# A quarter of the cache pages issued from the ScalarE queue instead of SyncE's

## The chip, the cores and the metric
One NeuronCore of one Trainium2 chip runs the whole program. The metric is the device time of one execution in microseconds; before the change it is 1716.66 us, the median of three runs (1715.72 to 1717.36).

## The reference, cut to what matters
One step of a decoder layer for 512 prompt tokens and for 8 sample sequences of 8 tokens each, all in float32. The layer has a token mixer and a mixture of experts; the change lies in one part of the mixer, the block-sparse attention of the sample tokens over a paged cache.

```python
def _moba_sample(q, k_new, v_new, cache_k, cache_v, page_table):
    n, h, t, dh = q.shape                      # 8 sequences, 8 heads, 8 tokens, 64
    ...
    blk_mean = page_mean[page_table[:, :n_full * ppb]].reshape(n, n_full, ppb, h, dh).mean(axis=2)
    blk_score = jnp.einsum('nhtd,nbhd->nhtb', qf, blk_mean)
    _, idx = lax.top_k(blk_score, k_sel)       # 3 of 8 blocks, for each query
    ...
    ks = cache_k[phys, hi].astype(F32).reshape(n, h, t, k_sel * MOBA_BLOCK, dh)
    vs = cache_v[phys, hi].astype(F32).reshape(n, h, t, k_sel * MOBA_BLOCK, dh)
    scores.append(jnp.einsum('nhtd,nhtkd->nhtk', qf, ks))
    ...
    p = jax.nn.softmax(jnp.concatenate(scores, axis=-1), axis=-1)
```

Each sequence has 2048 past tokens in 16 pages of 128 tokens; a page of keys or of values is 8 heads x 128 x 64 float32, 256 KB. The kernel reads all pages: 8 x 16 of keys and 8 x 16 of values, 256 pages, 64 MB. Which physical page is read comes from a page table, so each page is one DMA whose address is in a register.

## The kernel before, in words
The five engines run hand-written programs side by side and meet at semaphores. In the part that the change touches the sample sequences are taken in four pairs, p = 0 to 3. A pair has a key phase and a value phase, in the order that `SAMPLE_PHASES` writes out: k0, k1, v0, k2, v1, k3, v2, v3. Each phase has four chunks, c = 0 to 3; a chunk is four pages of each of the two sequences (n = 0, 1), eight DMAs and 2 MB.

A chunk is loaded into one of four ring slots, which are taken in the fixed turn 2, 1, 3, 0. A slot can be loaded again when TensorE has finished with the chunk in it: TensorE's last instruction on the chunk raises `used[slot]`, and eight landed DMAs raise `fill[slot]` by 16 each. The chunk that takes over a slot is therefore always the one four places later in the plan: chunk c of k1 follows chunk c of k0, v0 follows k1, k2 follows v0, v1 follows k2, k3 follows v1, v2 follows k3, and v3 follows v2. Then come the weights of the next stage (`pa`, `pb`, `in 7`, `in 9` and so on), each 2 MB and one DMA. All of these loads are issued by SyncE (SP), one after another in that order; for each it waits for `used[slot]` (lines 396 to 400) and calls `load_pages` (line 345), which for each sequence reads four page numbers into registers (line 354) and issues four DMAs (line 360 for keys, line 362 for values).

In a key phase (`key_phase`, `turn_keys`, `score` of the tensor block) TensorE transposes a chunk (line 1122, 32 transposes, first those of n = 0, then n = 1, four PSUM banks in turn), ScalarE copies banks 0 and 1 out (`take_keys`, line 737), VectorE banks 2 and 3 (line 1705), and TensorE forms the scores (line 1147). ScalarE's order of work in a chunk is: the two copies of n = 0; the scores of the chunk before (`take_scores`, line 747, from chunk 1 on); the two copies of n = 1; and, for p of 1 to 3 and the chunks 2 and 3, four exponentials of the pair before (`exps`, line 757; the last of them, line 761, of the new tokens). After the fourth exponential of chunk 3 VectorE sums and scales the probabilities (`norm_probs`, lines 1677 to 1684), and only then can TensorE start the value phase of the pair before: it transposes the probabilities (lines 1172 and 1175) and multiplies them with the values (line 1190). Line 1198 adds the new tokens. For the last pair the exponentials stand in the value phase of pair 2.

After v3 the output gates (line 1219) wait for the weights `in 7` and `in 9`.

Of the kernel before, what the change touches and what calls it, by code (L numbers as in the profile page):

```python
# [89 lines left out]
def bass_hybrid_step(nc, x_prompt, x_sample, c_prompt, c_sample, cache_k, cache_v, state_hgrn, page_table,  # L90
# [6 lines left out]
    with ExitStack() as ctx:  # L97
        def sb(name, cols, dt=F32):
            return ctx.enter_context(nc.sbuf_tensor(name, [P, cols], dt))

        def sem(name):
            return ctx.enter_context(nc.semaphore(name))
# [107 lines left out]
        pages = sb("pages", 128, I32)  # L210
# [15 lines left out]
        used = [sem(f"slot{s}_used") for s in range(6)]  # L226
# [9 lines left out]
        loads, where = [], {}  # L236
# [105 lines left out]
            in_after[(u - EARLY) * PRODUCTS // (len(in_units) - EARLY)].append(u)  # L342


        def load_pages(eng, what):


            kind, p, c = what
            slot, cache = where[what][0], cache_k if kind == "k" else cache_v
            keys = ring[slot].rearrange("p (n q c) -> p n q c", n=2, q=4)  # L350
            vals = ring[slot].rearrange("p (n h c) -> p n h c", n=2, h=BH)
            for n in range(2):
                j = (2 * p + n) * 16 + 4 * c
                _ins, pgs = nc.values_load_multi_w_load_instructions(
                    pages[0:1, j:j + 4], engines=[mybir.EngineType.SP], min_val=0, max_val=cache.shape[1] - 1,
                    skip_runtime_bounds_check_because="the table is clamped to the pool's pages on VectorE")
                for q in range(4):
                    page = cache[0, bass.ds(pgs[q], 1)]
                    if kind == "k":
                        eng.dma_start(keys[:, n, q], page.rearrange("o h (i r) d -> (o h i) (r d)", r=8)).then_inc(fill[slot], 16)  # L360
                    else:
                        eng.dma_start(vals[q:P:4, n], page.rearrange("o h (i r) d -> i (o h) (r d)", r=4)).then_inc(fill[slot], 16)  # L362
# [9 lines left out]
        def weights(w):  # L372
            return w.rearrange("(k p) n -> p k n", p=P)

        def slot_view(s, k, n):
            return ring[s].rearrange("p (k n) -> p k n", n=n)
# [3 lines left out]
        def _(sp):  # L380
# [7 lines left out]
            for c in range(2):  # L388
                slot = where[("ada", c)][0]
# [6 lines left out]
            for what, slot, f, n in loads[2:]:  # L396
                if what == ("k", 0, 0):
                    sp.wait_ge(clamped, 1)
                if n:
                    sp.wait_ge(used[slot], n)  # L400
                if what[0] == "ada":
                    src = weights(w_ada[0][:, what[1] * 512:(what[1] + 1) * 512])
                    sp.dma_start(slot_view(slot, 8, 512), src).then_inc(fill[slot], 16)
                elif what[0] == "in":
                    src = weights(w_in[0][:, what[1] * 512:(what[1] + 1) * 512])
                    sp.dma_start(slot_view(slot, 8, 512), src).then_inc(fill[slot], 16)
                elif what[0] in ("pa", "pb"):
                    src = weights((w_proj_a if what[0] == "pa" else w_proj_b)[0])
                    sp.dma_start(slot_view(slot, 4, D), src).then_inc(fill[slot], 16)
                elif what[0] == "out":  # L410
                    src = weights(w_out[0][:, what[1] * 512:(what[1] + 1) * 512])
                    sp.dma_start(slot_view(slot, 8, 512), src).then_inc(fill[slot], 16)
                else:
                    load_pages(sp, what)

            def job_weights(j, e, par):
                for c, w in enumerate((w_gate, w_up, w_down)):
# [191 lines left out]
        def _(act):  # L609
# [122 lines left out]
            def take_keys(s_, n):  # L732
                for hp in range(2):
                    act.wait_ge(key_mm, 7 * s_ + 4 * n + (0, 2)[hp] + 1)
                    if s_:
                        act.wait_ge(qks, s_)
                    act.activation(keyT[n][:, hp], ps[hp][:, :], ACT.Copy).then_inc(keyA, 1)
# [4 lines left out]
            def take_scores(p, c):  # L742
                act.wait_ge(qks, 4 * p + c + 1)
                for k in range(2):
                    for a in range(2):
                        at = 8 * a + 2 * c + k
                        act.activation(S[p % 2][:, c, a::2].rearrange("p r (i b g) -> p b g r i", b=2, g=2)[:, k],
                                       ps[4 + 2 * a + c % 2][:, 0:256].rearrange("p (b g r i) -> p b g r i", r=2, b=2, g=2)[:, k],
                                       ACT.Copy,
                                       accum_out=bs16[p % 2][:, at:at + 1])  # L750
                    act.drain().then_inc(ss_ev, 1)

            def exps(p, b0, b1):
                if b0 == 0:
                    act.wait_ge(sb_r, p + 1)
                for b in range(b0, b1):
                    act.activation(block_of(p, b), block_of(p, b), ACT.Exp, bias=sbias[:, b:b + 1], scale=0.125,
                                   accum_out=ssum[:, b:b + 1])
                    act.drain()
                if b1 == NBLK:  # L760
                    act.activation(snew[p % 2], snew[p % 2], ACT.Exp, bias=sbias[:, 8:9], scale=0.125,
                                   accum_out=ssum[:, 8:9])
                    act.drain().then_inc(sp_r, 1)

            for kind, p in SAMPLE_PHASES:
                if kind == "k":
                    if p >= 2:
                        act.wait_ge(spv, p - 1)
                    for c in range(4):
                        take_keys(4 * p + c, 0)  # L770
                        if c:
                            take_scores(p, c - 1)
                        take_keys(4 * p + c, 1)
                        if p and c >= 2:
                            exps(p - 1, 4 * c - 8, 4 * c - 4)
                    take_scores(p, 3)
                else:
                    act.wait_ge(nT_mm, p + 1)
                    if p:
                        act.wait_ge(spv, p)  # L780
                    act.activation(pnewT[0:64, :], ps[5][0:64, 0:P], ACT.Copy).then_inc(nT_r, 1)
                    for c in (0, 2):
                        act.wait_ge(sT_mm, 4 * p + c + 1)
                        act.activation(PT[:, c].rearrange("p e r t -> p r e t"), ps[c][:, :].rearrange("p (r e t) -> p r e t", r=4, t=TS),
                                       ACT.Copy).then_inc(sTA, 1)
                    if p == 2:
                        exps(3, 0, NBLK)
                    act.wait_ge(spv, p + 1)
                    if p:
                        act.wait_ge(of_mm, p)  # L790
                    act.activation(accS[:, 0:2], ps[6][:, :].rearrange("p (e r d) -> p e r d", e=2, r=4), ACT.Copy)\
                        .then_inc(accA, 1)
# [1280 lines left out]
```

## Time and profile before
| | |
|---|---|
| median of three runs | 1716.66 us |
| the profiled execution | 1712.27 us, span 1710.4 us |
| TensorE busy | 1489.0 us, 87% of the span |
| ScalarE (ACT) busy | 367.8 us, 22% |
| VectorE (DVE) busy | 489.7 us, 29% |
| granted TensorE clock, mean | 0.917 |
| DMA, 365.33 MB | mean 214 GB/s |
| cache pages, 256 DMAs from SP | 128 of keys, 128 of values, 256 KB each |

All times inside the program are microseconds from the start of the span. A name with a q behind it (SPq, ACTq, PEq) is the instruction queue of an engine, in which it reads registers, waits and issues DMAs; without it the row is work on the engine's data path. A DMA that an engine issues occupies its queue for the time that its row gives, and the data land later.

### The profile page before, as it was taken

Reading aid. Unit: us, or ns where it says so; the run is one execution under the profiler, and the core shown is the slowest. Engines: PE = TensorE matmul, PEld = TensorE weight load, DVE = VectorE, ACT = ScalarE, POOL = GpSimd, SP = SyncE. Lnnn points to the kernel's source line nnn. Section 1 sums busy time; section 2 is a strip of 40 time slices with the busy share of each in tenths; the row PEclk is TensorE's granted clock in tenths of the full one; section 3 lists DMA queues with packets and bytes.
Section 4 is the critical chain, followed back from the end, with each engine's and each line's share of the span. In section 5 each row is a group of like instructions: output and inputs, shape, how many; then the busy total and the mean of one; then the engine's idle time right before and its main releaser. Section 6 shows DMA issues by size and latency. Waiting matters only on the chain.

```text
span 1710.4 us, 39013 instructions
## 1 busy us (share of the span) xinstructions
PE 1489.0 (87%) x16145; PEld 961.0 (56%) x16145; DVE 489.7 (29%) x1087; ACT 367.8 (22%) x905; POOL 267.0 (16%) x356
## 2 busy tenths in 40 slices
PE   3999999987977876399998985899999999999980
PEld 2775555554666655277774464555555555555550
DVE  1104655643755444001111226111111111111115
ACT  2212225333336334000001112111111111111113
POOL 0000224612030000200000000222222222222220
PEclk8899999975899998699999966899999999999995
DMA  9664111132058999902002071599999999999944
GB/s 341 237 243 148 49 50 50 50 99 61 1 129 288 341 334 303 305 0 70 30 0 98 1 280 71 188 366 382 367 366 351 367 379 377 379 369 372 372 152 178
DMA packets 181776, 365.33 MB, mean 214 GB/s; under 512 B 13691, under 2 KB 46701, under 8 KB 181110
## 3 DMA queue, kind: packets, MB, share of 16 engines
q1 hardware_dynamic: 168390, 340.05, 55.7%
q0 software_dynamic: 13296, 24.05, 4.8%
q8 instruction: 61, 1.00, 0.2%
q14 instruction: 29, 0.24, 0.0%
HBM read 358.51 MB, written 22.41 MB: 223 GB/s over the span
## 4 chain that ended last, share of the span: by engine, by line
PE 78%; DVE 5%; DMA 5%; SPq 5%; issue 3%; ACT 2%; DVEq 1%; ACTq 0%; POOL 0%; POOLq 0%; PEldq 0%
PE bank L1337 20%; PE bank L1360 10%; PE bank L948 10%; PE bank L1219 7%; PE bank L1269 4%; PE bank L945 4%; PE bank L1236 4%; SPq L362 3%; PE bank L1346 2%; DMA arena<-in_w_in_dram 2%; PE bank L980 2%; PE bank L1122 2%; DMA arena<-in_w_ada_dram 1%; PE bank L1319 1%; PE bank L903 1%
## 5 line engine op out<-in xcount | busy, mean ns | idle before, releaser
L1337 PE MATMUL bank<-arena 128*32 128x256 f32 x6336 | 357.2, 381 | 1.3 <-DVE arena L1939 0.8
L1337 PEld LDWEIGHTS bank<-arena 128*32 128x32 f32 x6336 | 203.7, 110 | 138.6 <-issue 9.8
L1360 PE MATMUL bank<-arena 128*32 128x256 f32 x3168 | 184.6, 381 | 0.0
L948 PE MATMUL bank<-arena 128*128 128x512 f32 (+1 forms) x400 | 176.4, 595 | 0.0
L1948 DVE COPY arena<-bank 128x256 f32<-128x256 f32 x99 | 42.0, 425 | 416.3 <-PE bank L1337 416.3
L1219 PE MATMUL bank<-arena 128*128 128x288 f32 x512 | 128.1, 412 | 21.2 <-DMA arena<-in_w_in_dram 21.2
L576 POOL DMA_INDIRECT y_rows<-arena,cur_s x99 | 98.1, 991 | 280.7 <-ACT arena L844 166.4
L1360 PEld LDWEIGHTS bank<-arena 128*32 128x32 f32 x3168 | 96.0, 110 | 66.1 <-issue 5.5
L1219 PEld LDWEIGHTS bank<-arena 128*128 128x128 f32 x512 | 98.9, 193 | 49.0 <-issue 21.3
L948 PEld LDWEIGHTS bank<-arena 128*128 128x128 f32 (+1 forms) x400 | 69.9, 179 | 89.1 <-issue 88.4
L838 ACT ACTIVATE arena<-bank 128x128 f32<-128x128 f32 x99 | 27.4, 277 | 350.7 <-PE bank L1346 350.7
L1122 PE MATMUL bank<-cst,arena 128*128 128x128 f32 x512 | 66.3, 292 | 18.3 <-DMA arena<-in_cache_k_dram 8.3
L487 POOL TENSOR_TENSOR arena<-arena 128x512 f32<-128x512 f32 (+1 forms) x28 | 43.7, 1565 | 212.6 <-ACT arena L653 211.3
L1122 PEld LDWEIGHTS bank<-cst,arena 128*128 128x128 f32 x512 | 61.6, 151 | 24.9 <-DMA arena<-in_cache_k_dram 8.6
L1269 PE MATMUL bank<-arena 128*128 128x512 f32 (+1 forms) x160 | 70.8, 605 | 2.7 <-DMA arena<-in_w_out_dram 2.7
L844 ACT ACTIVATE arena<-bank 128x256 f32<-128x256 f32 x99 | 38.1, 385 | 144.8 <-PE bank L1360 144.8
L1738 DVE TENSOR_TENSOR arena<-arena,bank 128x288 f32<-128x288 f32 x32 | 12.4, 448 | 194.6 <-PE bank L1236 194.6
L945 PE MATMUL bank<-arena 128*128 128x288 f32 x256 | 66.0, 416 | 1.2 <-DVE arena L1427 0.9
L643 ACT ACTIVATE arena<-bank 128x512 f32<-128x512 f32 (+2 forms) x41 | 21.5, 524 | 201.3 <-PE bank L948 128.0
L1236 PE MATMUL bank<-arena 128*128 128x288 f32 x256 | 63.5, 407 | 0.6 <-PE bank L1219 0.6
L564 POOL DMA_INDIRECT arena<-h_rows,cur_g x34 | 34.4, 1013 | 172.2 <-issue 172.2
L945 PEld LDWEIGHTS bank<-arena 128*128 128x128 f32 x256 | 49.5, 197 | 15.1 <-DVE arena L1427 1.1
(325 smaller groups left out, 1689.2 us busy)
## 6 DMA issues: line engine op xcount, KB each, us to landing
arena<-in_w_gate_dram SPq DMA_DIRECT2D x33, 2048.0 KB
arena<-in_w_up_dram SPq DMA_DIRECT2D x33, 2048.0 KB
arena<-in_w_down_dram SPq DMA_DIRECT2D x33, 2048.0 KB, 16.8
arena<-in_cache_k_dram SPq DMA_DIRECT2D x128, 256.0 KB, 3.8
arena<-in_cache_v_dram SPq DMA_DIRECT2D x128, 256.0 KB, 4.6
arena<-in_w_ada_dram SPq DMA_DIRECT2D x12, 2048.0 KB, 19.5
arena<-in_w_in_dram SPq DMA_DIRECT2D x11, 2048.0 KB, 13.5
out_dram<-arena POOLq DMA_DIRECT2D x8, 512.0 KB, 3.4
```

The lines of the kernel that those rows point to most:

```text
L362: eng.dma_start(vals[q:P:4, n], page.rearrange("o h (i r) d -> i (o h) (r d)", r=4)).then_inc(fill[slot], 16)
L487: g.tensor_tensor(kdec[v % 2][:, 0:cols], af[:, h, 0:cols], diff[v % 2][:, 0:cols], ALU.mult)\
L576: g.indirect_dma_start(out=y_quarters, in_=yj[par][q], in_offset=None, out_offset=bass.IndirectOffsetOnAxis(ap=cur_s[par][:, q:q + 1], axi ...
L945: ins = MM(ps[in_bank[u]][:, 0:T // 2], w[:, k, m * P:(m + 1) * P], hT[:, k, cols], start=(k == 0), stop=(k == KD - 1))
L948: ins = MM(ps[in_bank[u]][0:rows(v), :], hT[:, k, v * P:v * P + rows(v)], w[:, k, :], start=(k == 0), stop=(k == KD - 1))
L1122: ins = TR(ps[hp][:, 256 * lo + hi:256 * lo + 256:2], keys[:, n, hp, P * (2 * hi + lo):P * (2 * hi + lo + 1)], ident)
L1219: ins = MM(bank, w[:, k, (m % 4) * P:(m % 4 + 1) * P], hT[:, k, cols], start=(k == 0), stop=(k == KD - 1))
L1236: ins = MM(bank, w[:, k, m * P:(m + 1) * P], x[:, k, cols], start=(k == 0), stop=(k == 3))
L1269: ins = MM(ps[banks[u % 4]][0:r, :], merged[:, k, t * P:t * P + r], w[:, k, :], start=(k == 0), stop=(k == KD - 1))
L1337: ins = MM(ps[2 + q % 2][ROWS * m:ROWS * m + ROWS, 0:256], xgT[par][:, k, ROWS * q:ROWS * q + ROWS], w[:, k, 256 * (m % 2):256 * (m % 2) + ...
L1360: ins = MM(ps[6 + q % 2][ROWS * m:ROWS * m + ROWS, 0:256], hid[q][:, c, ROWS * half:ROWS * half + ROWS], w[:, 2 * half + c, DQ * m:DQ * m ...
L1948: CP(gu[q], ps[2 + q % 2][:, 0:256]).then_inc(gu_ev, 1)
```

## The change
A table `after_keys` maps each key chunk to the chunk that takes over its slot, and `shared` is the set of these chunks: those of k1, v0, v1 and v2, 16 chunks. For a chunk in this set SP issues only the four DMAs of n = 0. The four of n = 1 are issued by ScalarE in the key phase, right behind its copies of n = 1, after a wait for `used[slot]`, with the page numbers read into ScalarE's registers. That is 64 of the 256 page DMAs. The other chunks (k0, k2, k3, v3) and all weights stay with SP; what is loaded, into which slot, and what waits for it is unchanged.

```diff
+        after_keys = {}
+        for m, (what, *_) in enumerate(loads):
+            if what[0] == "k":
+                after_keys[what] = loads[m + 4]
+        shared = {load[0] for load in after_keys.values()}
+
-        def load_pages(eng, what):
+        def load_pages(eng, engine_type, what, seqs):
...
-            for n in range(2):
+            for n in seqs:
                 j = (2 * p + n) * 16 + 4 * c
                 _ins, pgs = nc.values_load_multi_w_load_instructions(
-                    pages[0:1, j:j + 4], engines=[mybir.EngineType.SP], min_val=0, max_val=cache.shape[1] - 1,
+                    pages[0:1, j:j + 4], engines=[engine_type], min_val=0, max_val=cache.shape[1] - 1,
...
-                    load_pages(sp, what)
+                    load_pages(sp, mybir.EngineType.SP, what, (0,) if what in shared else (0, 1))
...
                         take_keys(4 * p + c, 1)
+                        what, slot, _f, n = after_keys["k", p, c]
+                        act.wait_ge(used[slot], n)
+                        load_pages(act, mybir.EngineType.Activation, what, (1,))
                         if p and c >= 2:
                             exps(p - 1, 4 * c - 8, 4 * c - 4)
```

## Rows read from the trace of the kernel before

**Rows 1.** The page: the chain that ended last, by engine.
```profile
PE 78%; DVE 5%; DMA 5%; SPq 5%; issue 3%; ACT 2%; DVEq 1%; ACTq 0%; POOL 0%; POOLq 0%; PEldq 0%
```
**Rows 2.** The same chain in order of time, 440 to 760: start, length, what.
```profile
631.20 0.64 SPq L362
...
687.46 0.60 SPq L362
...
689.30 30.66 DMA arena<-in_w_in_dram
```
**Rows 3.** Timeline of SP: start, us, engine, line, operation, count.
```profile
529.19 28.96 SPq L362 DMA_DIRECT2D arena<-in_cache_v_dram  x32
560.26 19.72 SPq L360 DMA_DIRECT2D arena<-in_cache_k_dram  x32
...
611.00 19.69 SPq L360 DMA_DIRECT2D arena<-in_cache_k_dram  x32
631.20 56.86 SPq L362 DMA_DIRECT2D arena<-in_cache_v_dram  x64
```
**Rows 4.** Timeline of TensorE, same columns; in brackets the idle time before and its end.
```profile
534.98 1.53 PE L1122 MATMUL bank<-cst,arena 128*128 128x128 f32 x12 [1.16 <-DVE arena L1705]
...
539.24 3.71 PE L1122 MATMUL bank<-cst,arena 128*128 128x128 f32 x32
...
555.83 0.30 PE L1172 MATMUL bank<-cst,arena 128*64 128x128 f32 x1 [2.79 <-DVEq L1684]
555.96 1.91 PE L1175 MATMUL bank<-cst,arena 128*128 128x128 f32 x16
...
569.74 6.33 PE L1122 MATMUL bank<-cst,arena 128*128 128x128 f32 x32 [4.26 <-DMA arena<-in_cache_k_dram]
...
604.94 0.30 PE L1172 MATMUL bank<-cst,arena 128*64 128x128 f32 x1 [2.78 <-DVEq L1684]
...
620.19 5.03 PE L1122 MATMUL bank<-cst,arena 128*128 128x128 f32 x32 [3.99 <-DMA arena<-in_cache_k_dram]
...
654.27 3.29 PE L1175 MATMUL bank<-cst,arena 128*128 128x128 f32 x16
657.49 5.39 PE L1190 MATMUL bank<-arena 128*32 128x256 f32 x96
```
**Rows 5.** Timeline of ScalarE in k0 and k1, columns as before.
```profile
507.93 1.08 ACT L737 ACTIVATE arena<-bank 128x512 f32<-128x512 f32 x2 [0.16 <-issue]
511.65 0.60 ACT L737 ACTIVATE arena<-bank 128x512 f32<-128x512 f32 x1 [2.64 <-PE bank L1122]
...
539.93 0.60 ACT L737 ACTIVATE arena<-bank 128x512 f32<-128x512 f32 x1 [3.22 <-PE bank L1122]
...
542.88 1.08 ACT L737 ACTIVATE arena<-bank 128x512 f32<-128x512 f32 x2 [0.16 <-issue]
543.86 0.54 ACT L757 ACTIVATE arena<-arena,blk 128x256 f32<-128x256 f32 x1
...
546.70 0.60 ACT L737 ACTIVATE arena<-bank 128x512 f32<-128x512 f32 x1
...
553.32 0.35 ACT L761 ACTIVATE arena<-arena,blk 128x64 f32<-128x64 f32 x1
```
**Rows 6.** Single lines of code: duration ns min/median/max, then first and last start.
```profile
L354 SPq TENSOR_LOAD <-pages x64: 294/297/508, 217.9 to 684.6; - x64
L360 SPq DMA_DIRECT2D arena<-in_cache_k_dram x128: 328/333/2176, 218.6 to 630.4; - x128
L362 SPq DMA_DIRECT2D arena<-in_cache_v_dram x128: 602/602/1442, 529.2 to 687.5; - x128
L860 ACTq TENSOR_LOAD <-ctl x1: 488/488/488, 1645.3 to 1645.3; - x1
```
**Rows 7.** Line 360's DMAs, issue to data landed.
```profile
DMA to landing us min/median/max: 2.8/3.8/5.2
```
**Rows 8.** Windows: stretch, us, busy PE, PEld, DVE, ACT, POOL, then PEclk, DMA share, GB/s.
```profile
659.70:688.10 28.40, 16.86 (x301) 11.72 (x293) 9.48 (x22) 7.39 (x22) 0.00 (x0) 0.88 0.93 301
```

## The prediction
> **What bounds the kernel now.** I read the chain of waits first, by engine: TensorE holds 78% of the span, SP's queue 5% [rows 1]. The same chain in order of time puts nearly all of SP's share in one stretch: from 631.20 to 688.1 each link is one value DMA that SP issues, and behind them stand the gate weights, which land at 720 [rows 2]. So at first sight the change takes work off an engine that is on the path. I then laid the three timelines side by side. SP issues k2 and k3 in 19.7 us each, 0.616 us per DMA, and the values in 28.96 us (v0) and 56.86 us (v2 and v3), 0.888 us per DMA [rows 3]; of that 0.602 us is the DMA instruction itself, and 0.297 us per four of them the load of the page numbers [rows 6]. What TensorE waited for is another matter. In the whole of k1, v0, k2, v1 and k3 it waited for pages twice, 4.26 us at the first chunk of k2 and 3.99 us at that of k3 [rows 4]. The key phases run at the pace of the round of TensorE, ScalarE and VectorE, and they end in a chain that passes through ScalarE: last exponential, at 553.32, then VectorE's scaling, then TensorE at 555.83 [rows 4, 5]. The reader is to see two things in ScalarE's rows: behind the copies of n = 1 it has a hole in chunks 0 and 1 (3.22 us before 539.93), and none in chunks 2 and 3: exponentials from 543.86 lead up to the next copy at 546.70 [rows 5].
>
> **What SP's relief is worth.** SP loses 64 DMAs: 16 of k1, 48 of v0, v1 and v2. At the means above that is 16 x 0.616 + 48 x 0.888 = 52 us of issuing. Part by part, none of it is on the path. k1, v0, v1: TensorE never waited for them. v2: with half of it gone SP is free 16 x 0.888 = 14.2 us before 659.6. But next in its queue is v3, whose chunk 0 goes into the slot of v2's chunk 0. TensorE starts on that one at 657.49 and takes a third of 5.39 us for each of three chunks, so it frees the slot at 659.3, and SP began v3 at about 659.7 (half of 56.86 us behind 631.20) [rows 3, 4]. SP's relief buys 0.3 us there; v3 itself is not shared and keeps its 28.4 us. The stretch of the chain that looked like SP's is a coincidence of two things that end together, and when one goes the other is late next. What is left is k2 and k3. Their first chunk is asked for when v0's (v1's) first chunk is used, as before, but now into empty DMA queues, as v0 (v1) was in earlier. It takes 569.74 - 560.26 = 9.48 us from first issue to TensorE's start, and 620.19 - 611.00 = 9.19 us [rows 3, 4]. With empty queues I estimate a quarter of 19.7 us for issuing plus the least landing, 2.8 us [rows 7]: 7.7 us. Gain 1.8 + 1.5 = 3.3 us at most, nothing at least; I take 3.0.
>
> **What ScalarE pays.** No DMA and no page load of ScalarE is in this trace, so its block is bounded by others' rows. It is a load of registers (0.488 us for the one load that ScalarE's queue has, 0.297 on SP) and four DMAs [rows 6]. At SP's pace, less SP's load, plus ScalarE's: values 4 x 0.888 - 0.30 + 0.49 = 3.74 us, keys 4 x 0.616 - 0.30 + 0.49 = 2.65 us. From below: if only the load held the queue, 0.5 us; from above, if each DMA had to sit out one of SP's, 5.5 us (second rival). I take SP's pace: it is the same instruction with the same addresses. Behind the block, in ScalarE's queue, stand the exponentials or the next chunk's copies; TensorE can't go on to the n = 1 transposes of the next chunk without those copies, and VectorE and TensorE can't start the value phase without the exponentials.
> In k0 the copies start at 507.93 and the second is done at 509.01; the next is wanted at 511.65 [rows 5]. The queue can run ahead of the data path, so 2.65 us from about 508.5 fit: 0 us.
> In k1, k2, k3 (48 DMAs of values): after chunk 0 TensorE and ScalarE have the same hole and VectorE's block choice is late besides, so I count 0. After chunk 1 the slot is empty at 534.98 + 1.53 = 536.51, the block ends at 540.25, wanted is 539.93: 0.3 us. After chunk 2 the slot is empty at 539.24 + 3.71 = 542.95, the second copy is handed over at about 543.4, the block ends at 547.1, and the exponentials that began at 543.86 begin then: 3.3 us, with no hole up to the next copy to take it in. After chunk 3 the same again, 3.3 us, straight into the start of the value phase. 6.9 us a phase, 20.7 us for three. That the next pair's slots are asked for later too needs no count of its own: every load of this part waits for a slot that TensorE frees.
>
> **TensorE's clock.** In this trace the first transposes behind a wait are slow: 32 of them take 6.33 and 5.03 us behind waits of 4.26 and 3.99 us, against 3.71 us in the run of work at 539.24; the 16 transposes that open a value phase took 1.91 us at v0 and 3.29 us at v2 [rows 4]. The waits before the value phases get 3.3 us longer, so v0's opening may lose its 1.4 us, and k3's first chunk 1.3 us more; in chunk 3 ScalarE would hide it. I add 1.5 us, with 0 and 5 as ends.
>
> **The sum.** 20.7 - 3.0 - 0.3 + 1.5 = 18.9 us, all before v2's first use, from where v3's 28.4 us of issuing, the gate weights' 30.66 us and the rest follow with the same lengths. Against the profiled execution's 1712.27 us that is 1731.2; the median of the runs is 4.4 us above it, so 1716.66 + 18.9 = 1735.6 us.
>
> The trace of v3 shows why more issuing would not simply be more data: 301 GB/s at a DMA share of 0.93 [rows 8]. The Trainium skill, in "DMA: Bandwidth & Descriptors", section "Issuing engines are not separate DMA queues", says that issuing from several engines "will only save the time on the sequencer it takes to initiate the DMA". By that rule the gain is confined to SP's 52 us, and the trace agrees in that only 7% of the DMA engines' time is free in that stretch; the rule would make the time no other.
>
> **Rivals.**
> 1. ScalarE's issue is cheap: its queue is held only by the register load, 0.5 us. Then the exponentials start at about 544.0 for 543.86, 0.1 us twice a phase, and the gains stay: 0.6 - 3.3 - 0.3 = -3.0 us at the best, 1713.7 us, and with less than the full gain no change. For it: nothing but that no ScalarE row contradicts it. Against it: the 0.602 us on SP. It decides the sign below a block of about 1 us; above that each further microsecond costs 6 to 7.
> 2. The two queues take turns. SP and ScalarE wait for the same slot and issue at the same time, so each of ScalarE's DMAs could sit out one of SP's; the change would then move work and save none. With SP starting 0.9 us ahead after chunk 2, both are done after eight DMAs, 543.2 + 8 x 0.7 = 548.8: a block of 5.4 to 5.5 us. (0.7 is 0.602 and half of the 0.888 - 0.602 - 0.297/4 = 0.21 us that one queue leaves between two DMAs.) Chunks 2 and 3 then cost 5.0 each, chunk 1 2.1, chunk 0 1.0, 13.1 a phase; in k0 8 x (0.333 + 0.1) + 0.5 = 4.0 us against the 3.15 from 508.5 to 511.65, three times over it, 2.5 us. 39 + 2.5 - 3.3 + 1.5 = +40 us, 1756 us. For it: the 0.602 us scales with what a DMA describes (0.333 for keys, in pieces twice as long [rows 6]), as work of a generator would. Against it: nothing in the trace has two such queues at work. "Perfetto Trace Analysis" of the Trainium skill, section "DMA Instruction — HWDGE (DVE, Sync)", says that a sequencer locks the generator for exclusive use and that the wait for the lock is in the reported time; no row before shows that, and by it 1756 would be the time.
> 3. SP's relief reaches v3 after all: 14.2 us of the 56.86 vanish and the end comes 14 us sooner, offset by ScalarE's cost as far as that is real; with the cheap block of rival 1 that gives 1702, with the full one 1721. It needs v3 to be loaded before v2's first chunk is used, which the one slot forbids.
>
> **How the numbers follow.** Forecast (SP's pace, 1730 to 1742): 0.58. Taking turns in whole or in part (1742 to 1760): 0.20. A block between 1 and 3 us (1718 to 1730): 0.10. Cheap issue: 0.10, of which I give 0.05 to faster and 0.05 to no change. SP's relief with it: 0.02, faster. What can be told from no change is 0.2%, 3.4 us. Faster 0.07, same 0.05, slower 0.88. The range 1723 to 1755 leaves out the cheap issue, part of the middle case and the far end of the turns, 0.2 in all.
>
> **What would show it.** In the changed profile ScalarE's queue has 64 DMAs; the 48 of values at 0.6 us each mean this forecast, at 1.2 us rival 2, under 0.1 us rival 1. The exponentials of chunk 2 in k1 start 3.3 us behind the copies instead of at once, the value phases start some 55 us apart instead of 49 (555.83 and 604.94 [rows 4]), SP shows holes in v0, v1 and v2 and still 28.4 us for v3, and TensorE's waits for k2 and k3 shrink by 1 to 2 us. If the value phases still stand 49 us apart, the forecast is wrong at its main term; if v3's first DMA starts before v2's first product, my reading of the slots is.

## The result, and the profile after

The changed kernel takes 1729.45 us (median of four runs, 1728.78 to 1737.29) against 1716.19 us for the one before in the same comparison (four runs, 1708.74 to 1717.36): 13 us more by the medians, and 16.6 us by the ratio of 1.0097, whose 95% interval of 1.0056 to 1.0138 is 10 to 24 us. The two profiled executions differ by 17.0 us in span (1727.4 and 1710.4). Forecast were 18.9 us. So it is slower, as forecast; the total is a little smaller than forecast, and it is made up differently.

TensorE in the changed kernel; columns as in [rows 4].
```profile
561.94 0.42 PE L1181 MATMUL bank<-cst,arena 128*64 128x128 f32 x1 [4.26 <-DVEq L1693]
562.15 3.33 PE L1184 MATMUL bank<-cst,arena 128*128 128x128 f32 x16
565.42 7.12 PE L1199 MATMUL bank<-arena 128*32 128x256 f32 x128
...
577.13 6.13 PE L1131 MATMUL bank<-cst,arena 128*128 128x128 f32 x32 [4.04 <-DMA arena<-in_cache_k_dram]
...
617.30 0.42 PE L1181 MATMUL bank<-cst,arena 128*64 128x128 f32 x1 [5.51 <-DVEq L1693]
...
634.97 6.22 PE L1131 MATMUL bank<-cst,arena 128*128 128x128 f32 x32 [5.26 <-DMA arena<-in_cache_k_dram]
...
675.22 0.42 PE L1181 MATMUL bank<-cst,arena 128*64 128x128 f32 x1 [5.49 <-DVEq L1693]
675.43 3.62 PE L1184 MATMUL bank<-cst,arena 128*128 128x128 f32 x16
...
716.73 3.64 PE L1199 MATMUL bank<-arena 128*32 128x256 f32 x32 [6.78 <-DMA arena<-in_cache_v_dram]
```
Line 1181 opens a value phase (it was line 1172). Both executions start the first key transposes at 495.67, so the stamps can be compared directly: the value phases start 6.1 us later (561.94 for 555.83), then 12.4 us (617.30 for 604.94), then 21.2 us (675.22 for 654.06). The wait in front of each has grown from 2.8 to 4.3 and 5.5 us.

ScalarE in k1; a row of ACTq is its instruction queue issuing DMAs (line 368, values). It answers to [rows 5].
```profile
537.10 3.17 ACTq L368 DMA_DIRECT2D arena<-in_cache_v_dram  x4
540.38 1.10 ACT L743 ACTIVATE arena<-bank 128x512 f32<-128x512 f32 x2 [3.59 <-PE bank L1131]
...
543.54 3.12 ACTq L368 DMA_DIRECT2D arena<-in_cache_v_dram  x4
546.71 0.54 ACT L763 ACTIVATE arena<-arena,blk 128x256 f32<-128x256 f32 x1 [2.66 <-issue]
...
553.19 3.46 ACTq L368 DMA_DIRECT2D arena<-in_cache_v_dram  x4
556.69 0.54 ACT L763 ACTIVATE arena<-arena,blk 128x256 f32<-128x256 f32 x1 [3.53 <-issue]
...
559.43 0.35 ACT L767 ACTIVATE arena<-arena,blk 128x64 f32<-128x64 f32 x1
```
The block behind chunk 1 fits into the hole, nearly (540.38 for 539.93). The one behind chunk 2 puts the exponentials at 546.71 that stood at 543.86, and the one behind chunk 3 puts the last exponential at 559.43 instead of 553.32: 2.9 us, then 6.1 us, and TensorE's value phase is 6.1 us late with it.

SP in the changed kernel; it answers to [rows 3].
```profile
567.88 20.15 SPq L366 DMA_DIRECT2D arena<-in_cache_k_dram  x32
588.54 23.27 SPq L368 DMA_DIRECT2D arena<-in_cache_v_dram  x16
624.50 20.15 SPq L366 DMA_DIRECT2D arena<-in_cache_k_dram  x32
645.16 65.90 SPq L368 DMA_DIRECT2D arena<-in_cache_v_dram  x48
```
SP issues sixteen DMAs of v1 in 23.27 us, and some 9 us of that are waits for slots. The last row holds v2's sixteen and v3's 32 and takes longer than the 64 of before (56.86 us), because v3 has to wait for v2's slots.

Duration ns min/median/max of the instructions; it answers to [rows 6].
```profile
L360 ACTq TENSOR_LOAD <-pages x16: 304/308/874, 501.6 to 666.4; - x16
...
L368 SPq DMA_DIRECT2D arena<-in_cache_v_dram x80: 602/602/1589, 529.3 to 710.5; - x80
...
L368 ACTq DMA_DIRECT2D arena<-in_cache_v_dram x48: 609/648/852, 529.3 to 669.3; - x48
```
A value DMA holds ScalarE's queue for 0.648 us in the median. Eight of the 48, those behind the first chunks of k2 and k3, are issued while SP issues keys; they take 0.609 to 0.656 us. The other forty are issued side by side with SP's values (in chunk 2 of k1 at 543.54 and 543.52, in chunk 2 of k2 at 599.75 and 599.73); they take 0.656 us in the median and up to 0.852.

### The profile page after: what moved, and what is told of

It is laid out like the page before. It is cut to its first block, busy times and chain, and to the rows that moved or that the text cites. A ratio compares the mean times of both kernels' runs of the same rounds, so it can differ in the third digit from the quotient of the medians.

```text
span 1727.4 us, 39015 instructions
## 1 busy us (share of the span) xinstructions
PE 1496.2 (87%) x16145; PEld 964.3 (56%) x16145; DVE 489.8 (28%) x1087; ACT 366.9 (21%) x905; POOL 266.7 (15%) x356
## 4 chain that ended last, share of the span: by engine, by line
PE 78%; DMA 6%; DVE 6%; SPq 3%; issue 2%; ACT 2%; ACTq 1%; DVEq 1%; POOL 0%; POOLq 0%; PEldq 0%
PE bank L1346 20%; PE bank L1369 10%; PE bank L957 10%; PE bank L1228 7%; PE bank L1278 4%; PE bank L954 4%; PE bank L1245 4%; PE bank L1131 3%; PE bank L1355 2%; PE bank L989 2%; DMA arena<-in_w_in_dram 2%; DMA arena<-in_w_ada_dram 1%; PE bank L1328 1%; SPq L368 1%; ACTq L368 1%
## 5 line engine op out<-in xcount | busy, mean ns | idle before, releaser
L1228 PEld LDWEIGHTS bank<-arena 128*128 128x128 f32 x512 | 98.3, 192 | 41.3 <-issue 12.9
L1747 DVE TENSOR_TENSOR arena<-arena,bank 128x288 f32<-128x288 f32 x32 | 12.4, 449 | 186.3 <-PE bank L1245 186.3
L649 ACT ACTIVATE arena<-bank 128x512 f32<-128x512 f32 (+2 forms) x41 | 21.5, 523 | 201.4 <-PE bank L957 128.0
L1714 DVE COPY arena<-bank 128x512 f32<-128x512 f32 x64 | 44.0, 691 | 56.5 <-PE bank L1131 55.7
## 6 DMA issues: line engine op xcount, KB each, us to landing
arena<-in_w_down_dram SPq DMA_DIRECT2D x33, 2048.0 KB, 15.7
```

What stands on the lines that cost most here:

```text
L1228: ins = MM(bank, w[:, k, (m % 4) * P:(m % 4 + 1) * P], hT[:, k, cols], start=(k == 0), stop=(k == KD - 1))
L1714: CP(keyT[n][:, hp], ps[hp][:, :]).then_inc(keyD, 1)
```

## The experiments

Each kernel is compared with the kernel before, run on the same chip. The profiles of different runs shift by up to 3 us before this part begins, so stamps are taken from the first key transposes of each profile. All in us; the last column is the time from the first gate product to the end of the span, which stays within 987 to 994.

| kernel | v0 starts | v1 | v2 | first gate product | rest | ratio to before, 95% interval |
|---|---|---|---|---|---|---|
| before | 60.2 | 109.3 | 158.4 | 224.4 | 990.3 | |
| changed | 66.3 | 121.6 | 179.6 | 243.0 | 988.7 | 1.0097, 1.0056 to 1.0138 |
| chunks01 | 59.9 | 106.6 | 157.0 | 223.0 | 987.7 | 0.9995, 0.9983 to 1.0007 |
| chunks23 | 67.5 | 122.3 | 180.6 | 247.8 | 987.2 | 1.0117, 1.0088 to 1.0146 |
| behind | 65.9 | 120.1 | 177.9 | 246.1 | 990.3 | 1.0124, 1.0099 to 1.0148 |
| relief_only | 60.3 | 107.3 | 157.6 | 222.8 | 988.8 | 0.9982, 0.9969 to 0.9995 |
| value_holes | 60.1 | 109.6 | 160.2 | 214.1 | 987.8 | 0.9960, 0.9946 to 0.9974 |
| late_reload | 60.1 | 109.1 | 160.1 | 216.8 | 987.2 | 0.9958, 0.9932 to 0.9984 |
| late_reload_changed | 66.7 | 121.5 | 180.3 | 236.6 | 987.7 | 1.0062, 1.0040 to 1.0084 |
| v3_only | 60.0 | 108.8 | 160.4 | 216.9 | 989.2 | 0.9964, 0.9942 to 0.9986 |
| gates_first | 60.4 | 107.4 | 157.3 | 204.4 | 993.9 | 0.9919, 0.9888 to 0.9950 |
| gates_late | 60.1 | 109.7 | 160.6 | 206.1 | 988.8 | 0.9899, 0.9874 to 0.9925 |
| combined | 60.1 | 109.5 | 160.5 | 203.3 | 990.6 | 0.9866, 0.9843 to 0.9890 |

Before, late_reload, gates_first and gates_late are the same up to v2's start, and they put it between 157.3 and 160.6. That is the noise of one profile, and no difference in the v columns below 3 us is read as anything. What the change costs up to v2 stands well above it and repeats: 6.1, 12.3 and 21.2 us at v0, v1 and v2 from before to changed, 6.6, 12.4 and 20.2 us from late_reload to late_reload_changed.

**Where the cost sits.** Two complements of the change: ScalarE issues only behind chunks 0 and 1 (`c < 2`), or only behind chunks 2 and 3 (`c > 1`); SP takes the rest.
```diff
-            if what[0] == "k":
+            if what[0] == "k" and what[2] < 2:
...
+                        if c < 2:
```


> ScalarE issues the n = 1 pages only behind chunks 0 and 1 of each key phase, where its queue has a hole; behind chunks 2 and 3 SP issues all eight as before (32 DMAs moved instead of 64). My theory (the cost is ScalarE's block ahead of the exponentials, 5.2 to 6.1 us a phase, only in chunks 2 and 3): the value phases stand 49.1 to 49.6 us apart as before, and the time is that of before within 3 us. Rival (the cost comes with the second queue as such, wherever it issues: shared descriptor generation, DMAs that interleave): half the DMAs, half the cost, value phases about 52 us apart, and 6 to 10 us over before.

> The complement of the run with chunks 0 and 1: ScalarE issues the n = 1 pages only behind chunks 2 and 3 of each key phase (32 DMAs). My theory: the whole cost of the change is here, value phases 55 to 58 us apart as in the changed kernel, time 12 to 18 us over before. Rival (cost goes with the number of DMAs on the second queue): half of it, 6 to 8 us.

Value phases of chunks01, then of chunks23:
```profile
555.83 0.30 PE L1182 MATMUL bank<-cst,arena 128*64 128x128 f32 x1 [2.77 <-DVEq L1694]
...
602.51 0.42 PE L1182 MATMUL bank<-cst,arena 128*64 128x128 f32 x1 [2.77 <-DVEq L1694]
...
652.97 0.30 PE L1182 MATMUL bank<-cst,arena 128*64 128x128 f32 x1 [2.78 <-DVEq L1694]
```
```profile
564.96 0.42 PE L1182 MATMUL bank<-cst,arena 128*64 128x128 f32 x1 [4.90 <-DVEq L1694]
...
619.76 0.42 PE L1182 MATMUL bank<-cst,arena 128*64 128x128 f32 x1 [5.44 <-DVEq L1694]
...
678.08 0.42 PE L1182 MATMUL bank<-cst,arena 128*64 128x128 f32 x1 [5.80 <-DVEq L1694]
```
The same number of DMAs on ScalarE, 32 in each. In chunks 0 and 1 they cost nothing: the wait in front of each value phase is 2.8 us, as before, and the time is that of before within 2 us. In chunks 2 and 3 they cost 1.0117, all that the change costs, and somewhat more than the 12 to 18 us expected (20 us, 15 to 25). The cost is in the place, not in the number or in the second queue.

**Behind the exponentials.** The same 64 DMAs, issued later in ScalarE's order of work.
```diff
                         take_keys(4 * p + c, 1)
+                        if p and c >= 2:
+                            exps(p - 1, 4 * c - 8, 4 * c - 4)
+                        if c == 3:
+                            take_scores(p, 3)
                         what, slot, _f, n = after_keys["k", p, c]
                         act.wait_ge(used[slot], n)
                         load_pages(act, mybir.EngineType.Activation, what, (1,))
-                        if p and c >= 2:
-                            exps(p - 1, 4 * c - 8, 4 * c - 4)
-                    take_scores(p, 3)
```


> The same 64 DMAs from ScalarE, but in its order of work they stand behind the exponentials, and in chunk 3 behind the copies of the last scores as well. My theory: in chunk 3 the value phase no longer waits for the block, which saves 2.8 to 3.3 us a phase; in chunk 2 the block still stands before the next chunk's copies, 2.8 us, since ScalarE has no hole there. Value phases about 52 us apart (49.1 before, 55 to 58 changed), time 5 to 10 us over before. Rival (it is the number of DMAs on ScalarE or in the generator that counts, not what is queued behind them): as the changed kernel, 55 to 58 us apart, 13 to 17 us over before.

ScalarE in k1 and at the start of v0:
```profile
549.67 2.91 ACTq L368 DMA_DIRECT2D arena<-in_cache_v_dram  x4
552.68 1.08 ACT L743 ACTIVATE arena<-bank 128x512 f32<-128x512 f32 x2 [3.53 <-issue]
...
561.51 2.91 ACTq L368 DMA_DIRECT2D arena<-in_cache_v_dram  x4
564.46 0.27 ACT L791 ACTIVATE arena<-bank 64x128 f32<-64x128 f32 x1 [3.52 <-issue]
```
This expectation failed: 1.0124, 21 us, instead of 5 to 10 us. The block is no longer in front of the exponentials, and the wait before each value phase is back at 2.8 us. But behind chunk 2 it now stands in front of the copies of chunk 3 (552.68), and TensorE waits for these 2.90 us in k1, 2.88 in k2 and 3.65 in k3. In k0's chunk 3, where it used to fit a hole, it stands in front of k1's first copies, 2.39 us. Behind chunk 3 it stands in front of the copies of the value phase (564.46), and there it costs little by itself: TensorE waits 0.34, 1.07 and 0.96 us. Value phases stand 54.2 and 57.8 us apart. The products of v1 and v2 also take 8.82 and 9.15 us for 7.80 and 7.32 before, at a granted clock of 0.80 and 0.77. So what the other order saves at the value phase comes back in front of other copies and as a slower clock.

**SP's relief alone.** Nobody loads the n = 1 pages of k1, v0, v1 and v2.
```diff
+        halved = {(kind, p, c) for kind, p in (("k", 1), ("v", 0), ("v", 1), ("v", 2)) for c in range(4)}
...
-            for n in range(2):
+            for n in range(1 if what in halved else 2):
```


> The kernel before with the n = 1 pages of k1, v0, v1 and v2 not loaded by anyone (64 of the 256 page DMAs left out, stale data is read in their place): SP has its full relief and ScalarE has no block. My theory (SP's issuing up to v2 is not on the path, since v3 waits for the slots that v2 frees): the value phases 49.1 us apart, v3's first DMA within 0.5 us of TensorE's first product of v2 as before, time within 3 us of before, at the best 3 us less. Rival (SP's 57 us stretch in the chain is worth what it shows): 14 us less for v2's sixteen DMAs, up to 52 us for all.

```profile
629.44 58.40 SPq L363 DMA_DIRECT2D arena<-in_cache_v_dram  x48
```
Ratio 0.9982, 3.1 us less (0.9 to 5.3), with 64 DMAs and their 16 MB gone altogether. SP issues 48 DMAs of v2 and v3 in 58.40 us where it took 56.86 for 64 [rows 3]: what it saves on v2 it waits for v2's slots. Its last DMA of v2 now starts at 650.30, and then it stands still until 659.23, when it reads the first page numbers of v3. That is 5.6 us behind the start of v2 (653.64), and before it was 5.6 us as well (659.67 and 654.06). (The expectation's sign, v3's first DMA within 0.5 us of v2's first product, was already off for the kernel before: 660.13 and 657.49.) SP's stretch in the chain of waits was worth 3 us, 5 by the far end of the interval, not 14 or 52.

**The reload of x.** In the next stage GpSimd reloads x (2.3 MB) while the gate weights are on their way. The same edit was made on the kernel before and on the changed one. It also holds back what stands behind the reload in GpSimd's queue, eight small loads of 0.37 MB together. GpSimd's reload in the kernel before, then in the changed one; the weights `in 7` are issued at 689.30 and 712.30:
```profile
699.43 2.21 POOL L538 DMA_DIRECT2D arena<-in_x_prompt_dram  x4 [195.14 <-DVEq L1690]
```
```profile
726.43 2.20 POOL L544 DMA_DIRECT2D arena<-in_x_prompt_dram  x4 [222.57 <-DVEq L1699]
```
```diff
             g.wait_ge(ot_r, 4)
+            for c in (7, 9):
+                g.wait_ge(fill[where[("in", c)][0]], where[("in", c)][1])
```


> The kernel before, with one edit: GpSimd's reload of x (2.3 MB, wanted much later) also waits until the first gate weights have landed, so it cannot share the DMA engines with them. Theory (the weights' last 30 us are shared with this reload: in the kernel before it starts 10 us behind the weights' issue, in the changed one 14 us, and that is why the changed kernel wins back 4.4 us there): the weights land 24 to 27 us behind their issue instead of 30.8, and the time is 3 to 6 us under before. Rival (the reload is fast enough or the weights' own 8.4 MB set the time): weights still 30 us behind, time that of before.

> The same edit on the changed kernel. Theory: there the reload started later relative to the weights, so there is less to win, 0 to 3 us at the weights; the changed kernel is then 17 to 21 us over the late-reload version of before instead of 13 to 17, which is ScalarE's cost without what the next stage gave back. Rival: the difference between changed and before stays what it was.

SP's issue of the gate weights and TensorE's first product with them, in late_reload and then in late_reload_changed:
```profile
693.81 10.53 SPq L406 DMA_DIRECT2D arena<-in_w_in_dram  x2
...
713.92 18.65 PE L1221 MATMUL bank<-arena 128*128 128x288 f32 x64 [10.40 <-DMA arena<-in_w_in_dram]
```
```profile
712.64 10.39 SPq L412 DMA_DIRECT2D arena<-in_w_in_dram  x2
...
732.52 17.16 PE L1230 MATMUL bank<-arena 128*128 128x288 f32 x64 [10.07 <-DMA arena<-in_w_in_dram]
```
Without the reload both kernels have the weights 20 us behind their issue (20.1 and 19.9). With it, the kernel before took 30.8 us (689.30 to 720.09 [rows 2]) and the changed one 26.4 us (712.30 to 738.70). By these profiles the reload, with the small loads behind it, costs 10.7 us there before and 6.5 after. Both are more than expected. The kernels in the table that leave the order of the weights alone fit: where the reload starts 11 to 12 us behind the issue of `pa` (before, chunks01, chunks23, behind, relief_only), the first gate product comes 31 to 33 us behind it; where it starts 13 to 16 us behind (v3_only, changed, value_holes), 24 to 28 us; where it is held back, 21 us.

That the changed kernel wins 4 us here is not shown to belong to the change. chunks23 and behind carry ScalarE's blocks too, their reload starts early (10.2 and 10.9 us behind `in 7`, 10.1 before, 14.1 in the changed kernel), and they win nothing (31.6 and 30.0 us). The times do not settle it either: 1.0062 over 0.9958 is 17.8 us between the pair, against 16.6 us without the edit, well within the intervals.

**Where SP does bound.** ScalarE issues only what is on the path, in the hole of its queue in the value phases: half of the first chunks of k2, k3 and of two chunks of v3 (value_holes, 16 DMAs), or of v3 alone (v3_only, 8, whose edit is shown; value_holes names the first chunks of v0 and v1 too).
```diff
+        after_values = {}
+        for m, (what, *_) in enumerate(loads):
+            if what in (("v", 2, 0), ("v", 2, 1)):
+                after_values[what] = loads[m + 4]
...
                                        ACT.Copy).then_inc(sTA, 1)
+                    for c in range(2):
+                        if ("v", p, c) in after_values:
+                            what, slot, _f, n = after_values["v", p, c]
+                            act.wait_ge(used[slot], n)
+                            load_pages(act, mybir.EngineType.Activation, what, (1,))
```


> ScalarE issues the n = 1 pages that are on the path and only in holes of its queue, in the value phases: those of the first chunk of k2 and of k3, and of the first two chunks of v3 (16 DMAs); all others are SP's. My theory: ScalarE's cost is nothing; k2's and k3's first chunk arrive 0.5 to 1.5 us sooner each (SP's eight DMAs take 4.0 to 4.6 us to issue, half of them 2); v3 is issued in 21 us instead of 28.4 but its data then come at the DMA engines' rate, 25 us, so 3 us sooner; in all 2 to 6 us under before. Rival (any DMA on ScalarE's queue costs): over before.

> One part of the combined version alone: ScalarE issues the n = 1 pages of v3's first two chunks (8 DMAs), all else as before. Theory (v3's end is set by SP's issuing, 28.4 us, and behind it by the DMA engines at about 25 us): v3 issued 5 to 7 us sooner, its last data 2 to 3 us sooner, time 2 to 5 us under before. Rival (what it wins at v3 is lost at the weights, which meet the reload of x sooner): no change.

Both are faster and alike, 0.9960 and 0.9964 (6 to 7 us). Half of k2's and k3's first chunk on ScalarE brought nothing: TensorE waits 4.48 and 4.14 us for them in value_holes, 4.26 and 3.99 before [rows 4]. Half of v3's first chunks is the whole of it, as far as the intervals tell. That is a little more than was expected for either. In the profiles the gain has two parts. SP comes to the weights `pa` 29.6 us (v3_only) and 29.4 us (value_holes) behind the start of v2, 34.1 before; and the first gate product follows 27.0 and 24.5 us behind that, 32.0 before, with the reload later beside the weights. The block is not free either: v3's value phase starts 21.5 and 22.2 us behind v2's, 20.1 before. But TensorE still waits for v3's last pages (2.64 and 3.19 us), so this delay is off the path.

**The order of the weights, and all together.**
```diff
-        plan += [("pa",), ("pb",), ("in", 7), ("in", 9), ("in", 8), ("in", 10), ("out", 0), ("out", 1)]
+        plan += [("in", 7), ("in", 9), ("pa",), ("pb",), ("in", 8), ("in", 10), ("out", 0), ("out", 1)]
...
-        slots += [TURNS[n] for n in (0, 1, 2, 3, 2, 3, 0, 1)]
+        slots += [TURNS[n] for n in (0, 1, 2, 3, 0, 1, 2, 3)]
```


> The second part alone: the two weights of the first gates are asked for ahead of the two projections', reload of x not delayed. Theory: the first gate weights no longer have 4.2 MB ahead of them, 11 us at 0.37 MB/us, but the reload of x still meets them; first gate product 8 to 12 us sooner, some of it lost to waits for the projections' weights: 5 to 10 us under before. Rival (all four weights are needed within 10 us, so the order changes nothing): within 2 us of before.

> The combined version without ScalarE's 8 DMAs: order of weights and late reload. Theory: nearly all of the combined version's 21 us is in the weights behind v3, so 15 to 19 us under before; v3's last chunk is then what the first gate waits for. Rival (the 8 DMAs on ScalarE carry a larger part): 8 to 14 us under before.

> From the kernel before: ScalarE issues the n = 1 pages of v3's first two chunks only (8 DMAs, in the hole of its queue in v2's value phase), the reload of x waits for the first gate weights, and the weights of the first gates are asked for ahead of the two projections' (which are needed one step later). Theory (the end of this part is set by SP's 28.4 us of issuing v3 and then by 8.4 MB of weights plus 2.3 MB of x at the DMA engines' rate): v3 issued 7 us sooner and landed 3 us sooner, first gate product 8 to 14 us sooner, of which waits for the projections' weights take some back: 8 to 16 us under before. Rival (all four weights are needed at once anyway, and the DMA engines set the time): 3 to 7 us under, as the run with 16 DMAs in the value phases.

The combined kernel: ScalarE's block in v2's value phase, then TensorE's first gate product.
```profile
662.47 7.34 ACTq L368 DMA_DIRECT2D arena<-in_cache_v_dram  x8
669.85 0.52 ACT L765 ACTIVATE arena<-arena,blk 128x256 f32<-128x256 f32 x1 [10.81 <-issue]
```
```profile
698.95 18.64 PE L1232 MATMUL bank<-arena 128*128 128x288 f32 x64 [0.35 <-DVEq L1703]
```
TensorE no longer waits for gate weights at all (0.35 us and for VectorE, where it waited 21.25 us for the DMA). The order of the weights alone gives 0.9919 (14 us, more than the 5 to 10 expected), with the late reload 0.9899, as expected, with ScalarE's eight DMAs too 0.9866: 1690.98 us against 1712.06 us, 23 us less by the ratio, where 8 to 16 were expected. The intervals of the first two overlap, and so do those of the last two, so neither what the late reload adds to the order nor what the eight DMAs add to both is told apart. This version beats both kernels.

## Why the prediction was right, point by point

**SP's relief is off the path: right.** relief_only puts it at 3.1 us, 5.3 at most. v3 waits for v2's slots, as read from them, and keeps its length of issuing: 28.6 us from its first DMA to the end of its last (682.47 to 711.06), 27.9 before (660.13 to 688.06).

**ScalarE's block: right in place and in length, its effect overpriced by 5 us.** Forecast was a block of 3.74 us, 3.3 us of delay for each of chunks 2 and 3, 0.3 for chunk 1, 20.7 in all. From the load of the page numbers to the end of the fourth DMA the twelve blocks of values take 3.4 to 3.9 us, most of them 3.6. The load takes 0.308 us and not 0.488, the four DMAs as long as forecast. The delay of the value phases is 6.1 us in k1, then 617.30 - 577.13 = 40.2 us from k2's first transposes to v1, for 35.2 before, 5.0 us; in k3 40.3 for 33.9, 6.4 us, of which 1.2 are the first transposes at a slower clock (6.22 for 5.03 us). Of k1's 6.1 us 0.6 is a slower clock as well: the second half of chunk 3's transposes takes 2.53 us, where it takes 1.96 in k2. That leaves 15.7 us for 20.7. The block behind chunk 2 pushes the exponentials by 2.8 us in k1, 2.6 in k2 and 2.8 in k3, the one behind chunk 3 by another 2.4 in k2 and in k3: each is 0.5 to 0.9 us below the 3.3 of the forecast (k3 without its slower clock).

**Faster first chunks of k2 and k3: wrong.** This is the step of the working that failed, a gain of 3.0 us "into empty DMA queues". The queues did run empty. Windows of the changed kernel (columns as in [rows 8]):
```profile
553.00:561.90 8.90, 4.16 (x96) 2.53 (x96) 2.64 (x7) 4.38 (x19) 0.00 (x0) 0.69 0.73 235
561.90:565.00 3.10, 3.06 (x15) 3.06 (x16) 0.69 (x1) 0.91 (x3) 0.00 (x0) 0.50 0.03 9
565.00:567.90 2.90, 2.90 (x52) 1.80 (x54) 0.69 (x1) 0.56 (x1) 0.00 (x0) 0.99 0.02 6
```
and of the kernel before, at the same place:
```profile
555.80:560.20 4.40, 4.37 (x61) 3.27 (x65) 1.38 (x2) 1.47 (x3) 0.00 (x0) 1.00 0.93 296
```
A DMA share of 0.02 instead of 0.93, and yet k2's first chunk took 577.13 - 567.88 = 9.25 us from first issue to first transpose, for 9.48 before, and k3's 10.47 for 9.19. Over the profiles of all thirteen kernels it is 8.35 to 10.43 us at k2 and 9.19 to 10.67 at k3, so neither difference means anything. The estimate added the least landing of a single DMA, 2.8 us, to the time of issuing. But the eight DMAs of k2's first chunk are issued in 3.9 us, from 567.88 to 571.82, and land over 6.6 us, the first at 570.51 and the last at 577.09. Before it was the same 6.5 us (563.17 to 569.70), with the queues full at the start. The term that was wrong is this one: the pace of landing sets the time, not the pace of issuing.

**The clock: right in kind, too small.** Forecast 1.5 us, with 5 as the end. TensorE's clock fell to the lower of its two levels (0.50, 1.2 of 2.4 GHz) already in k1's chunk 3, at 551.4, behind the new wait of 2.20 us for ScalarE's copies; that is why the first window above has 0.69. It was back at 1.00 from 558.2, in the wait before v0, and fell again as the sixteen transposes began behind the wait of 4.26 us: 0.50, where it was 1.00 before. They take 3.33 us for 1.91; first products and their slots are late with them. From a value phase's start to the next key transposes it is 15.19 for 13.91 us (v0) and 17.67 for 15.25 (v1); from v2's start to SP's first DMA of v3 7.3 for 6.1. With the 1.2 us of k3's first transposes and the 0.6 in k1 that is 6.7 us. Some 1.3 us of it are the longer wait for k3's pages (5.26 for 3.99), which is landing and lies within the spread above. The clock's own part, 5.4 us, is still past the far end of the forecast.

**What the sum left out.** "The gate weights' 30.66 us follow with the same length" was off by 4.4 us, in the changed kernel's favour: there the reload of x met them later, which chunks23 and behind do not repeat. And 1.6 us go in the rest of the program, inside the table's spread. The measured sum in the profiles: 15.7 (ScalarE) + 6.7 (clock and landing) + 0.6 (v3's issue) = 23.0 us at the end of v3's issue (711.1 for 688.1), - 4.4 at the weights, - 1.6 behind them, 17.0. The total of 18.9 came close in part by luck. ScalarE was priced 5.0 us too high and 4.4 us came back at the weights, while the clock, with the landing, took 5.2 us more than it was given and the 3.0 us for the first chunks were not there. Each part is read from one pair of profiles, in which single stretches move by up to 3 us.

**The rivals.** Cheap issue fell: 0.65 us per DMA. Taking turns fell as a doubling: forty of the 48 DMAs are issued side by side with SP's and take 0.656 us in the median, 0.85 at the most, while SP's stay at 0.602. The Trainium skill states that a sequencer locks the descriptor generator for exclusive use ("Perfetto Trace Analysis", section "DMA Instruction — HWDGE (DVE, Sync)"). By that the reported time should grow where both issue, and it does: in the kernel behind, 24 of ScalarE's value DMAs meet no DMA of SP's and take 0.610 us in the median, and the 16 that stand beside SP's values take 0.695. The runs don't show whether the lock or something else is the cause. SP's relief reaching v3 fell with relief_only.

## What to carry to other kernels

A long run of one queue in the chain of waits shows who was last, not what its relief is worth: look for what its next item waits for (here the slot that TensorE frees), and take the work away altogether for one run to bound the gain. Before a DMA issue is given to a compute engine, look in that engine's rows for a hole of the block's length at that very place; 3.3 us in a hole cost nothing here, and the same block ahead of the exponentials cost 2.4 to 3.3 us each time. And when a stage ends in a wait for several transfers, ask which of them is needed first and what else is on the DMA engines: ordering them gave more than all the issue time that could be moved.

## What was not expected of the hardware

- 2.3 MB of reload and 0.37 MB of small loads on GpSimd's queue beside 8.4 MB of weights on SP's delayed the first gate weights by 10.7 us (30.8 against 20.1 us). That is more than the 7 us that 2.7 MB take at the 0.378 MB/us of that stretch. In the kernel before, `in 7` was issued at 689.30 and used at 720.09; the reload was issued 10 us later and had landed by 715.6.
- The load of four page numbers took ScalarE's queue 0.308 us in the median, where the one register load of its queue in the kernel before took 0.488 us.
- Two queues that issue value DMAs at the same moment slow each other by about a tenth and no more: 0.610 us alone and 0.656 to 0.695 us side by side on ScalarE, 0.602 us on SP either way.
